# Meta tile's value products in four column strips of TensorE

**Profiler page.** How to read it: one execution, slowest core, us unless ns; L and a number is a source line. 1 busy time by engine, 2 the same in 40 slices (tenths; PEclk the granted TensorE clock), 3 DMA queues, 4 the chain that set the end, 5 groups by cost and what they waited for, 6 DMA issues and landing times. The chain is left out here.

```text
span 1954.8 us, 23517 instructions
## 1 busy us (share of the span) xinstructions
PE 1713.7 (88%) x9068; PEld 815.7 (42%) x9068; DVE 541.4 (28%) x1204; ACT 458.1 (23%) x1044; POOL 120.7 (6%) x131
## 2 busy tenths in 40 slices
PE   7998989788887469999958999992999998999994
PEld 3444564455555235555533555551333332332331
DVE  2101200577775223333211333332211111111110
ACT  2244200334332224544410010100111111111110
POOL 0000000000003000000000000001011111110100
PEclk9999999899999789999958999995999999999997
DMA  3140110200002640111026231207799999999984
GB/s 131 54 131 33 49 48 0 94 33 32 16 33 76 224 135 30 52 38 43 33 112 262 73 102 70 77 33 305 279 371 403 406 404 400 391 406 380 399 312 120
DMA packets 80185, 321.96 MB, mean 165 GB/s; under 512 B 16184, under 2 KB 39904, under 8 KB 66416
## 3 DMA queue, kind: packets, MB, share of 16 engines
q1 hardware_dynamic: 64848, 276.54, 36.6%
q0 software_dynamic: 9792, 31.25, 5.8%
q10 hardware_dynamic: 5456, 12.90, 1.7%
HBM read 284.30 MB, written 46.86 MB: 169 GB/s over the span
## 5 line engine op out<-in xcount | busy, mean ns | idle before, releaser
L1368 PE MATMUL ps<-wg,xt 128*128 128x512 f32 x432 | 199.5, 611 | 5.4 <-DMA wg<-w_in 5.4
L2036 PE MATMUL ps<-eu,xsT 128*32 128x512 f32 x1152 | 174.2, 607 | 10.6 <-DMA fu<-w_expert_up 10.6
L260 PE MATMUL ps<-wbuf,wide 128*128 128x512 f32 (+3 forms) x464 | 171.3, 529 | 9.2 <-issue 9.2
L2036 PE MATMUL ps<-eg,xsT 128*32 128x512 f32 x1152 | 172.2, 601 | 4.6 <-DVE hid L1988 3.2
L2036 PE MATMUL ps<-fu,xsT 128*32 128x512 f32 x384 | 173.8, 607 | 0.0
L2036 PE MATMUL ps<-fg,xsT 128*32 128x512 f32 x384 | 171.8, 601 | 0.0
L2036 PE MATMUL ps<-ed,hT 128*32 128x512 f32 x1152 | 169.6, 594 | 1.5 <-ACT hT L1966 1.5
L2036 PE MATMUL ps<-fd,hT 128*32 128x512 f32 x384 | 169.3, 594 | 0.0
L1976 DVE TENSOR_TENSOR xsT<-ps,wnT 128x512 f32<-128x512 f32 x48 | 30.9, 686 | 464.2 <-PE ps L2044 464.2
L1769 PE MATMUL ps<-wb,wide 128*128 128x512 f32 x288 | 134.1, 620 | 13.5 <-DVE mg L1672 6.9
L255 PE MATMUL ps<-wide,wbuf 128*128 128x512 f32 (+1 forms) x384 | 130.9, 504 | 11.1 <-issue 11.1
(11 more groups left out here) (315 smaller groups left out, 2064.3 us busy)
## 6 DMA issues: line engine op xcount, KB each, us to landing
eg<-w_expert_gate SPq DMA_DIRECT2D x23, 2048.0 KB, 18.4
eu<-w_expert_up SPq DMA_DIRECT2D x23, 2048.0 KB, 18.5
ed<-w_expert_down SPq DMA_DIRECT2D x23, 2048.0 KB, 18.2
fg<-w_expert_gate SPq DMA_DIRECT2D x8, 2048.0 KB, 21.1
fu<-w_expert_up SPq DMA_DIRECT2D x8, 2048.0 KB, 14.0
fd<-w_expert_down SPq DMA_DIRECT2D x8, 2048.0 KB, 13.9
gt<-g_dram SPq DMA_DIRECT2D x9, 1024.0 KB, 5.7
wbuf<-w_in SPq DMA_DIRECT2D x8, 1024.0 KB, 5.7
```

The costliest lines, as they stand in the source:

```text
L260: last = pe.matmul(bank[0:rows(a), 0:n], T.xnT[:, k, c0:c1], w(k)[:, 0:n], start=(k == 0), stop=(k == KC - 1))
L1368: mm = pe.matmul(ps[2 + (n + j) % 2][:, :], xt[:, n, k * P:(k + 1) * P], wg[:, j, k, :], start=(k == 0), stop=(k == KC - 1))
L2036: last = pe.matmul(bank[c, :], rows[:, c], mine if q < 3 else other, start=start, stop=stop)
```

**Starting point.**

| what | before |
|---|---|
| median of 3 runs | 1954.93 us (1954.76 to 1956.65) |
| the profiled execution | 1956.59 us, span 1954.8 us |
| TensorE matmul busy | 1713.7 us, 88% of the span |
| ScalarE busy | 458.1 us, 23% |
| value product of the meta tile ends; next matmul starts | 94.5 us; 100.4 us |
| attention-value product of the meta tile ends; next matmul starts | 277.1 us; 282.3 us |
| granted clock of TensorE, 87.5 to 94.5 us and 94.5 to 110 us | 1.00 and 0.78 |
| expert stage, 1500 to 1600 us: TensorE busy, DMA share | 99.08 of 100 us, 1.02 |

**Reference program.**

```python
x = rms_norm(h, w_norm_mix)            # h: tokens x 1024; meta tokens are 16 of the rows
v = x @ w_in[:, 1024:1536]             # 512 columns, kind "hv" in the kernel
akv = x @ w_in[:, C_AK:C_AK + 256]     # attention keys and values, kind "akv"
```

**Patch.** The meta tile's job in the blocks hv and akv no longer issues one product of 16 output partitions and n columns for each of the 8 slices of the contraction. It issues four, of n/4 columns each, and writes them to partitions 0, 32, 64 and 96 of the same bank. ScalarE gathers the four parts with four copies. The other jobs are as they were.

```diff
+                elif a == MT:
+                    c0, c1 = cols(a)
+                    w4 = n // 4
+                    for k in range(KC):
+                        for q in range(4):
+                            last = pe.matmul(bank[32 * q:32 * q + META, 0:w4], T.xnT[:, k, c0:c1], w(k)[:, q * w4:(q + 1) * w4],
+                                             start=(k == 0), stop=(k == KC - 1))
                 else:
                     c0, c1 = cols(a)
                     for k in range(KC):
...
-                if kind == "hv":
+                if kind in ("hv", "akv") and a == MT:
+                    dst = T.v if kind == "hv" else T.akv
+                    for q in range(4):
+                        last = act.copy(dst[0:META, MT, q * (n // 4):(q + 1) * (n // 4)], bank[32 * q:32 * q + META, 0:n // 4])
+                    last.then_inc(s_free[j % 4], 1)
+                elif kind == "hv":
                     act.copy(T.v[0:r, a, :], bank[0:r, :]).then_inc(s_free[j % 4], 1)
                 elif kind == "akv":
                     act.copy(T.akv[0:r, a, :], bank[0:r, 0:256]).then_inc(s_free[j % 4], 1)
```

**Outcome.** The kernel needs nearly the same time, 0.26% less.

| what | before | after |
|---|---|---|
| median, 22 runs each | 1958.70 us (1954.76 to 1962.29) | 1953.23 us (1950.18 to 1959.86) |
| ratio, 95% interval | | 0.9974 (0.9966 to 0.9982) |
| the profiled execution | 1956.59 us, span 1954.8 | 1950.53 us, span 1948.7 |
| TensorE matmul busy | 1713.7 us | 1705.6 us |
| ScalarE busy | 458.1 us | 458.9 us |

The kernel is faster: by the ratio 5.1 us (3.5 to 6.7); the two medians lie 5.5 us apart. The forecast was 1948.0 us, from the 1954.93 us of three runs; over 22 runs the kernel before stands at 1958.70 us.

The account below looks back on a forecast made before the run. TensorE was taken to bound the kernel where the change acts; the value product gives 4.5 to 5.3 us, the attention-value product 1.7 to 2.7, less a few tenths for the clock: 6.9 us, so 1948.0 us, range 1944.8 to 1951.6.

Parts of the forecast that it names:

- That TensorE's products bound this place: Meta tile's value (7.0 us) and attention-value (3.6 us) products delay the next block's weight request; a shorter product moves it forward.
- That strips overlap with short passes too: In both meta-tile products, four passes run together in the strips; a 128-column round should take 0.11 us.
- The rival, short passes without overlap: In both products, each pass pays a transpose's 0.16 us; 64 passes take 10 us, kernel near 1964 us; chance of slower 0.04.
- The length of the products: After the change the value product takes 1.7 to 2.5 us and the attention-value product 0.9 to 1.9 us.
- The upper bounds: Slowest round of four passes: 0.16 us for 128 columns, as transposes took; 0.12 us for 64, where the load may show.
- ScalarE's four copies cost nothing: Behind each product, four small copies in place of one run inside the waits for weights and cost the path nothing.
- The clock after the pause: Behind the pause TensorE's clock may return later, taking a few tenths of a us off the gain.
- The sum: Both products together give 6.2 to 8.0 us, less a few tenths for the clock: 6.9 us.
- the starting point: The whole kernel's time before the change, 1954.93 us from three runs, from which the forecast 1948.0 us was taken.

**Why the prediction was wrong.**

**The main cause of the measured outcome.** TensorE does the meta tile's two products with four passes at a time in the four strips. The value product fell from 7.0 to 1.94 us and the attention-value product from 3.6 to 1.09 us. With the value product alone in strips the kernel gained 4.7 us (2.7 to 6.7), with the other alone 3.5 us (1.8 to 5.1). With all parts in one strip, same passes and copies, the value product took 7.16 us and the gain was gone: ratio 1.0007 (0.9997 to 1.0016).

**That TensorE's products bound this place: right.** The forecast said that both products lie on the path, since the weights of the next block are requested only at their end. The first request moved from 94.53 to 89.36 us and the second from 277.07 to 268.65 us, and the idle time behind them stayed within 0.3 us, at 6.03 and 5.55 us (5.90 and 5.28 before). With the product issued five times the next block started 27.45 us later and the kernel took 26.8 us more (23.9 to 29.8).

**That strips overlap with short passes too: right.** The forecast took this from the expert stage's 512-column passes. It also read there the 0.43 us pace of a full-width pass; those rows hold narrow passes only, but full-width passes of the projection start 0.43 us apart too. The rival, short passes without overlap and the kernel at 1964 us, did not come.

**The length of the products: right, at the quick end of the bounds.** Forecast were 1.7 to 2.5 us and 0.9 to 1.9 us, measured 1.94 and 1.09 us. Rounds of four passes start 0.109 us apart with 128 columns and 0.056 us with 64, as far apart as single passes do when all parts lie in one strip: a round costs what one pass costs. The upper bounds, 0.16 us from a transpose and 0.12 us, had charged a weight load that stays hidden.

**ScalarE's four copies cost nothing: right.** They take 1.06 and 0.85 us, inside waits of 6.03 and 5.55 us.

**The clock after the pause: its share is not shown.** The forecast took off a few tenths for a clock that may return later. Behind the first pause TensorE runs at half speed for a while, its passes 0.85 us apart in place of 0.43. In the profiled pair full speed came back 4.3 us after the restart before and 6.0 us after, two more passes at half speed or 0.9 us. But with the same short value product it came back after 3.4 and 3.5 us in two other executions, and with a value product of 5.9 us or more after 5.2, 5.2, 5.8 and 5.8 us in four. So it comes back sooner or later from one execution to the next, and no effect of the change can be read from it.

**The sum: 6.9 us forecast, 5.1 us (3.5 to 6.7) measured, 6.1 us (3.7 to 8.4) when the changed kernel was timed again.** The direction and the order are right, and 6.9 us lies just beyond the first interval. In the traces the two products with the pauses behind them, up to the first pass of the next block, took 21.85 us before and 14.61 and 15.22 us in two executions after, 7.2 and 6.6 us less. Whether 1 to 2 us of that are lost later in every execution stays open: the first comparison says so, the second does not exclude either, the two products alone gained 8.2 us together, and the five-fold product passed on 26.8 of 27.5 us. The traces give no sign of it. From 500 us to the last pass, against the one trace of the kernel before, the changed kernel lost 1.0 and 4.6 us in two executions, but all parts in one strip lost 1.7 us and the strips one after the other 4.7 us, while the value product alone and the attention-value product alone won 1.3 and 1.8 us. In eight profiled executions (the kernel before, the changed one twice, and five kernels that differ only in these products) the untouched parts took between 1840.4 and 1849.0 us, a spread larger than the whole gain.

**The step that failed: the starting point.** The forecast took its 6.9 us from 1954.93 us, the median of three runs, and gave 1948.0 with a range to 1951.6 us. Over 22 runs the kernel before takes 1958.70 us (1954.76 to 1962.29): all three runs lay in the lowest part of its own scatter, by luck or by the occasion, which no run tells (on two later occasions it took 1958.38 us over 26 runs and 1957.99 us over 16), and 3.8 us of the miss of 5.2 us are that. From 1958.70 the same sum gives 1951.8 us, 1.4 us from the measured 1953.23; that rest is the gain, sized at 6.9 us where the medians lie 5.5 us apart. The bounds of the products alone were 6.2 to 8.0 us. The range went 2 to 3 us beyond them on either side, without saying for what, and the starting point alone was off by more. The sign of it was in the runs as well as in the page: three runs with a spread of 1.9 us, and a granted clock that fell to 0.78 behind a pause. Two profiled executions of the changed kernel, with both products alike at 1.94 and 1.09 us, had spans of 1948.7 and 1955.0 us. Of these 6.3 us, 5.4 arose at two places far from the change: at each the second execution ran its passes in part at half clock (granted 0.67 and 0.56, against 1.00 in the first) and waited about 1 us longer for a transfer.

**What to carry to other kernels.**

A product with few stationary columns can be cut along its moving columns and issued in the four strips, part by part in turn for each slice of the contraction; on the path it then took 28 to 30% of its time (7.0 to 1.94 us, 3.6 to 1.09 us). The order matters as much as the place: with the same strips filled one after the other the value product took 5.90 us instead of 1.94. Before a change worth 0.3% is forecast, ask how far the kernel's own runs scatter; where the clock changes at each pause, three runs that agree within 2 us did not fix the level to better than 4 us, and the forecast is better made as a difference. To find where two executions part, compare the starts of the same instructions: at equal times the later one has other work, and a lower clock there need not be a loss.

**What the runs showed of the hardware that was not expected.**

Behind one and the same pause of 2.80 us the clock fell in one execution and not in another of the same kernel: from the start of the first of eight passes of 512 columns to that of the next group it took 5.20 us at a granted clock of 0.67, and 3.51 us at 1.00.

A cut into four times as many passes is nearly free in one strip: 7.16 us for 64 passes of 128 columns against 7.0 for 16 of 512, and 3.75 us for 64 passes of 64 columns against 3.6. From start to start, four passes of 128 columns take 0.437 us and one of 512 takes 0.429 us. The loads of 16 columns, 97 ns each as records, stay hidden behind passes that start 0.109 and 0.056 us apart. The Trainium skill, in "TensorEngine Tiling (Array Packing)", section "Instruction Overhead", puts an overhead of about 60 cycles on each matmul, with one moving column as slow as 60. Added to each pass, 60 cycles at 2.4 GHz would make the 48 further passes 1.2 us longer, an estimate; they took 0.16 and 0.15 us more. As a floor under short passes it agrees: passes of 64 columns take half the time of those of 128 (0.056 and 0.109 us), so none shows down to this width, and no run here has a shorter pass.

With the strips filled one after the other the passes are not wholly serial. The view gives stretches of 0.4 us within the first strip and at the border to the second, with TensorE's busy time and, in brackets, the passes of the value product under way, then the same for loads:

```profile
88.40:88.80 0.40, 0.40 (x6) 0.35 (x5) 1.00 0.00 0
89.25:89.65 0.40, 0.40 (x10) 0.36 (x7) 1.00 0.00 0
```

Six within a strip, ten at the border. The first pass of the second strip starts 6 ns behind the thirteenth of the first, and from there the two strips run side by side for four passes each. Three borders of four passes at 0.109 us are 1.3 us, and 7.16 less 1.3 is 5.9 us, as measured. So a pass starts ahead of up to three that were issued before it, and no further. The Trainium skill, "TensorE: Matmul & The Clock Gate", section "The mechanism", says that matmuls start and end in strict order of issue. By these start times the order of starts was not kept; the records carry no number of the part that they belong to, so that reading rests on the starts alone: with all parts in one strip no two passes started less than 0.109 us apart, so a pass 6 ns behind its neighbour can't be of the same strip.

In the changed kernel the four passes of a round start 6 to 7 ns apart. The Trainium skill, "TensorE: Matmul & The Clock Gate", section "Measured speedup vs the span model", gives about 4 ns for each further tile of the array; the trace has a little more.
